# First MLP projection of two slices made by halves of 256 tokens

### What is the reference?

```python
h = rmsnorm(x, g_mlp[layer])
x = x + jnp.square(jax.nn.relu(h @ w1[layer])) @ w2[layer]
return rmsnorm(x, g_final)
```

### Which lines change?

In the slices `c == 1` and `c == 2` each matmul of 512 tokens in `up` becomes two of 256 tokens, which write the two halves of the same PSUM bank. With `c == 1` the two halves follow one another within each step `k`; with `c == 2` all eight steps are made for the first half, then all eight for the second. The start flag is set on the first `mm3` of the bank alone and the stop flag on the last. Slices 0 and 3 stay, and so do all waits and signals.

```diff
+HALF = SEQ // 2
...
                 pe.wait_ge(f_relu, UPS * c + n - 1)
+            if c == 2:
+                for half in range(2):
+                    toks = slice(HALF * half, HALF * half + HALF)
+                    for k in range(KT):
+                        w = slice(P * k, P * k + P)
+                        mm = mm3(ps[:, bank, toks], w_hi[:, u % RING, w], w_lo[:, u % RING, w], hT_hi[:, k, toks],
+                                 hT_lo[:, k, toks], k == 0 and half == 0, k == KT - 1 and half == 1)
+                unit_done(mm)
+                return
             for k in range(KT):
...
                 w = slice(P * k, P * k + P)
-                mm = mm3(ps[:, bank, :], w_hi[:, u % RING, w], w_lo[:, u % RING, w], hT_hi[:, k, :], hT_lo[:, k, :],
-                         k == 0, k == KT - 1)
+                if c == 1:
+                    for half in range(2):
+                        toks = slice(HALF * half, HALF * half + HALF)
+                        mm = mm3(ps[:, bank, toks], w_hi[:, u % RING, w], w_lo[:, u % RING, w], hT_hi[:, k, toks],
+                                 hT_lo[:, k, toks], k == 0 and half == 0, k == KT - 1 and half == 1)
+                else:
+                    mm = mm3(ps[:, bank, :], w_hi[:, u % RING, w], w_lo[:, u % RING, w], hT_hi[:, k, :],
+                             hT_lo[:, k, :], k == 0, k == KT - 1)
             unit_done(mm)
```

### What did one profiled run look like?

The page is one execution under the profiler, slowest core; times in us unless marked ns, Lnnn a source line. Parts: engine busy times, 40 slices in busy tenths (PEclk is TensorE's granted clock), DMA queues, the critical chain, the costliest instruction groups (busy, mean ns, idle before and its releaser), DMA issues.

```text
span 755.7 us, 10007 instructions
## 1 busy us (share of the span) xinstructions
PE 741.0 (98%) x3754; PEld 613.8 (81%) x3754; DVE 498.1 (66%) x937; ACT 360.9 (48%) x630; POOL 54.0 (7%) x51
## 2 busy tenths in 40 slices
PE   6999999999999999999999999999999999999996
PEld 5878888888888888888888888888888888888884
DVE  4669998676666763546742576756676567556687
ACT  7524631266666664642332655434444345334454
POOL 2210000000000100000000100011000200020014
PEclk9999999999999999999999999999999999999999
DMA  7674339942224431326338563788278935795322
GB/s 248 192 171 122 95 103 175 195 115 72 70 70 126 154 112 28 110 84 225 96 100 251 130 149 84 186 241 190 65 161 248 203 100 111 202 263 131 73 56 112
DMA packets 99506, 106.19 MB, mean 141 GB/s; under 512 B 10541, under 2 KB 68577, under 8 KB 98433
## 3 DMA queue, kind: packets, MB, share of 16 engines
q1 hardware_dynamic: 93120, 87.05, 40.2%
q0 software_dynamic: 5504, 16.78, 12.1%
q10 hardware_dynamic: 832, 1.71, 1.1%
HBM read 89.70 MB, written 5.34 MB: 126 GB/s over the span
## 4 chain that ended last, share of the span: by engine, by line
PE 94%; DVE 2%; issue 1%; ACT 1%; DMA 1%; POOL 0%; SPq 0%; DVEq 0%; ACTq 0%
PE ps L1671 28%; PE ps L1672 28%; PE ps L1673 28%; PE ps L1950 3%; PE ps L1976 3%; PE ps L1966 1%; DMA mixA<-in_x 1%; PE ps L1747 1%; DVE w_lo L1464 1%; PE ps L1875 1%; PE ps L1859 1%; DVE x L1513 1%; PE ps L1879 0%; PE ps L1836 0%; POOL w_lo L579 0%
## 5 line engine op out<-in xcount | busy, mean ns | idle before, releaser
L1671 PE MATMUL ps<-hT_hi,w_hi 128*128 128x512 f32 x384 | 151.0, 393 | 0.3 <-DVE hT_lo L1029 0.3
L1673 PE MATMUL ps<-hT_hi,w_lo 128*128 128x512 f32 x384 | 149.6, 390 | 0.0
L1672 PE MATMUL ps<-hT_lo,w_hi 128*128 128x512 f32 x384 | 149.6, 390 | 0.0
L1671 PE MATMUL ps<-w_hi,hT_hi 128*128 128x512 f32 x288 | 113.7, 395 | 0.4 <-POOL w_lo L579 0.4
L1673 PE MATMUL ps<-w_hi,hT_lo 128*128 128x512 f32 x288 | 112.3, 390 | 0.0
L1672 PE MATMUL ps<-w_lo,hT_hi 128*128 128x512 f32 x288 | 112.1, 389 | 0.0
L1464 DVE TENSOR_TENSOR w_lo<-raw,w_hi 128x1024 fp32r<-128x1024 f32 x78 | 95.5, 1234 | 22.9 <-ACT w_hi L897 21.5
L897 ACT ACTIVATE w_hi<-raw 128x1024 fp32r<-128x1024 f32 x78 | 81.7, 1052 | 56.2 <-PE ps L1673 56.2
L654 ACT ACTIVATE w_hi<-raw 128x1024 fp32r<-128x1024 f32 x62 | 64.2, 1058 | 57.2 <-PE ps L1673 54.7
L1671 PE MATMUL ps<-w_hi,fa_hi 128*128 128x512 f32 x224 | 87.1, 389 | 0.0
L1672 PE MATMUL ps<-w_lo,fa_hi 128*128 128x512 f32 x224 | 87.1, 389 | 0.0
(11 more groups left out here) (258 smaller groups left out, 999.2 us busy)
## 6 DMA issues: line engine op xcount, KB each, us to landing
raw<-in_w SPq DMA_DIRECT2D x64, 512.0 KB, 4.9
raw<-in_w_in SPq DMA_DIRECT2D x44, 512.0 KB, 5.1
raw<-raw POOLq DMA_DIRECT2D x8, 1024.0 KB, 7.0
raw<-in_w_glu SPq DMA_DIRECT2D x8, 512.0 KB, 3.8
raw<-in_w_out SPq DMA_DIRECT2D x8, 512.0 KB, 3.7
T_w<-in_w SPq DMA_DIRECT2D x8, 512.0 KB, 6.6
T_w<-in_w POOLq DMA_DIRECT2D x8, 512.0 KB, 8.9
raw<-in_w POOLq DMA_DIRECT2D x8, 512.0 KB, 7.3
```

The source lines that it names most:

```text
L1671: nc.tensor.matmul(dst, a_hi, b_hi, start=start, stop=False)
L1672: nc.tensor.matmul(dst, a_hi, b_lo, start=False, stop=False)
L1673: return nc.tensor.matmul(dst, a_lo, b_hi, start=False, stop=stop)
```

### How long did it take before?

| | |
|---|---|
| time, median of 3 runs | 757.35 us (756.99 to 757.97) |
| span of the profiled execution | 755.7 us |
| TensorE busy (matmuls / weight loads) | 741.0 us (98%) / 613.8 us (81%) |
| VectorE busy | 498.1 us (66%) |
| ScalarE busy | 360.9 us (48%) |
| GpSimd busy | 54.0 us (7%) |
| chain that ended last | TensorE 94% of the span |
| DMA, mean over the span | 141 GB/s |

### What did the forecast say?

TensorE alone was taken to set the time where the change acts; 384 pairs at 15 ns more each were summed to 5.6 us, with nothing taken away against it. Forecast 762.8 us, range 756.5 to 769.

### Faster or slower?

The kernel now needs 0.71% more time.

The changed kernel takes 762.63 us (762.13 to 764.46, 4 runs) against 757.44 us before (756.99 to 757.97, 4 runs): a ratio of 1.0071, 95% interval 1.0056 to 1.0085. That is 5.19 us more. The profiled execution's span grew from 755.7 to 760.9 us.

What follows compares the result with a forecast made beforehand.

Steps and rivals of the forecast that it cites:

- What bounds the kernel: Second and third slice's first projection: TensorE busy 43.00 us of 43.00, so growth there moves the end almost one for one.
- the charge: Some 14 ns per 512-column matmul interval isn't column time; paid per matmul, a pair takes 242 instead of 227 ns, 5.6 us.
- The open term: Halves' weight loads: 188 ns is latency, loads follow at 111 ns or less; if a half takes 135 ns, cost 16 us.
- The way to the other side: The 14 ns is slack of long matmuls; halves start every 111 ns, pair 222 ns, kernel 755.4 us; faster by over 0.2%: 0.08.

### Why was the prediction right?

**What bounds the kernel.** The prediction said that TensorE alone sets the time in the two slices and that what it loses there reaches the end in full. Before and after, it is busy for 43.00 us of 43.00 in both slices at a granted clock of 1.00, and 5.10 us lost in the two stretches became 5.2 us of span. With the halves in all four slices the loss was 10.0 us, twice as much.

**The main cause.** A matmul of 256 to 512 columns in this projection, with the weight load that goes with it, costs its columns at 2.4 GHz plus about 13.3 ns, and the change makes 384 matmuls and loads more. A matmul of 512 columns takes 226.7 ns (213.3 + 13.3), one of 256 takes 120.0 ns (106.7 + 13.3), so a pair of halves costs 240.0 ns for what took 226.7, and 384 x 13.3 ns is 5.1 us. The measured change is 5.19 us, from 757.44 to 762.63 us. Further cuts bear out the charge: with the tokens cut into 320 and 192, the matmuls of 320 columns took 146 ns (133.3 + 13), and cut into 384 and 128, those of 384 took 174 ns (160 + 14).

**The size of the term.** The prediction read the charge as some 14 ns off the intervals of the long matmuls, took 15 ns more for a pair, and summed to 5.6 us. The sum has small slips: 384 x 15 ns is 5.8 us, and the forecast of 762.8 us lies 5.45 us above the 757.35 us known then, which is nearer to 384 x 14 ns. Timed over a whole slice instead of a few starts the charge is 13.3 ns, hence 5.1 us.

**The open term, the weight load.** The prediction said that the recorded 188 ns of a load are latency, that loads can follow one another at 111 ns or less, and that they just fit behind a half. They do fit: the half's interval is 120.0 ns. With the tokens cut into 320 and 192 the short matmuls took 112 ns, although their columns are 80 ns; cut into 384 and 128, those of 128 columns took 112 ns as well, with their loads as far apart. Those kernels took 769.70 and 780.84 us, the second in a single run. So the intervals stop falling 8 ns below a half's 120 ns, and these two cuts cost 12.0 and 23.1 us, more than two and four times as much as the change did. The Trainium skill, "TensorE: Matmul & The Clock Gate", section "LDWEIGHTS (loading the stationary operand)", gives a load its columns divided by 1.2 in ns, an estimate of 107 ns for 128 columns. The 112 ns of the short matmuls lie near that. That the 111 ns came so close to the floor is partly luck: the prediction took them from eight matmuls of 128 columns in plain float32, whose columns alone take about 108 ns (an estimate from two such matmuls of 512 columns, 430 ns each). They gave a bound on the spacing of loads, and no floor.

**The way to the other side.** A faster kernel needed the 13.3 ns to be slack of the long form alone, with halves every 111 ns as in those eight small matmuls, which stream plain float32 and so say nothing of a half. The halves start every 120.0 ns, so the charge is paid by the short form in full. The same page of the Trainium skill, section "Back-to-back issue gap", adds only about 2.5 ns to the columns for a matmul by itself, without the time of a weight load, and says that in a stream of loads and matmuls both set the spacing. By the 2.5 ns alone the estimate for this change would be about 1 us. Here, where each matmul has its load, the traces show about 13.3 ns at 256, 320, 384 and 512 columns.

**Where the charge comes from.** When one of three matmuls in each step loaded 64 weight columns instead of 128, and wrote half as many partitions, three matmuls took 350 instead of 360 ns and the kernel 760.19 us. So the charge isn't a constant of issuing a matmul: 10 ns of the 40 that three matmuls pay went with the width of the weights or of the output of one of them. Nor does a matmul always pay it in full: the first of 128 columns behind longer ones let the next start after 60 ns, 7 more than its columns, and the first of 192 after 88 ns, 8 more. That the charge is in part a stretch of the weight load which the running matmul doesn't hide fits this, but isn't shown. The floor of 112 ns goes with the loads and not with the length of the matmul, since the loads start that far apart with matmuls of 192 and of 128 columns alike, and a short matmul has been seen to need only 60 ns. Why the loads come no closer stays open.

### What carries over to other kernels?

Where TensorE runs without a gap, read the cost of a matmul as the interval from start to start over a long stretch, take off the columns at the granted clock, and charge the rest to each matmul: cutting matmuls in two costs that rest once per cut, and joining them would give it back. Ask as well how close the shorter form comes to the shortest interval seen with weights of the same width and operands of the same type, because below it the streamed columns no longer matter. The recorded duration of a load or a matmul answers neither question.

### What was not expected of the hardware?

Matmuls of 192 and of 128 columns with 128 weight columns started at the same 112 ns, while 256, 320, 384 and 512 columns all cost their columns plus 13 to 14 ns. Yet the first matmul of 128 columns behind longer ones took only 60 ns, since the load for the next one had begun together with it. And halving the weight columns of one matmul in three, and the partitions it writes, gave 10 ns per three, not the 6.7 ns of a charge in proportion. Plain float32, which the trace marks with the same f32, took 430 ns for 512 columns where the projection's float32r took 226.7 ns.
